# Latent attention unrolled into sixteen steps, and the layer norms rearranged

**Trace summary.** How to read it: one execution, slowest core, us unless ns; L and a number is a source line. 1 busy time by engine, 2 the same in 40 slices (tenths; PEclk the granted TensorE clock), 3 DMA queues, 4 the chain that set the end, 5 groups by cost and what they waited for, 6 DMA issues and landing times.

```text
span 2573.3 us, 29085 instructions
## 1 busy us (share of the span) xinstructions
PE 2472.8 (96%) x11448; PEld 2024.4 (79%) x11448; DVE 1087.6 (42%) x1383; ACT 891.1 (35%) x1403; POOL 188.0 (7%) x252
## 2 busy tenths in 40 slices
PE   7989999999998999998999999999999999999997
PEld 7666788887877888886788888888877787788886
DVE  3443533435564543345545322223245524433334
ACT  3342422323452332234444423332245533522222
POOL 3000500002001300002000000000000001100001
PEclk9899999999998999998999999999999999899999
DMA  5612323232311322232222332222321132232231
GB/s 148 89 49 66 101 96 100 95 98 82 107 42 50 110 87 98 98 98 65 82 65 82 98 98 82 82 82 82 102 67 50 50 98 91 74 105 92 98 98 65
DMA packets 187040, 219.96 MB, mean 85 GB/s; under 512 B 20531, under 2 KB 141568, under 8 KB 186832
## 3 DMA queue, kind: packets, MB, share of 16 engines
q1 hardware_dynamic: 183200, 206.13, 25.3%
q0 software_dynamic: 3760, 12.73, 2.3%
HBM read 213.60 MB, written 5.24 MB: 85 GB/s over the span
## 4 chain that ended last, share of the span: by engine, by line
PE 92%; DVE 4%; ACT 2%; POOL 1%; issue 1%; DMA 0%; SPq 0%; POOLq 0%; ACTq 0%; DVEq 0%
PE A L484 46%; PE B L484 42%; PE C L484 1%; DVE Y L1670 1%; DVE WL L1546 1%; PE C L734 0%; ACT WH L1050 0%; DMA X<-in_x 0%; ACT Y L1143 0%; ACT ar L1053 0%; PE C L959 0%; DVE st L1658 0%; POOL st L2150 0%; PE C L800 0%; POOL st L2136 0%
## 5 line engine op out<-in xcount | busy, mean ns | idle before, releaser
L1546 DVE TENSOR_TENSOR WL<-RAW,WH 128x2048 fp32r<-128x2048 f32 (+1 forms) x197 | 450.4, 2286 | 751.4 <-ACT WH L1050 751.4
L1050 ACT ACTIVATE WH<-RAW 128x2048 fp32r<-128x2048 f32 (+1 forms) x197 | 376.0, 1909 | 667.3 <-PE A L484 601.4
L484 PE MATMUL B<-XH,WH 128*128 128x512 f32 x1360 | 539.2, 396 | 0.8 <-DVE XL L1556 0.8
L484 PE MATMUL B<-XL,WH 128*128 128x512 f32 x1360 | 531.9, 391 | 0.0
L484 PE MATMUL B<-XH,WL 128*128 128x512 f32 x1360 | 531.7, 391 | 0.0
L484 PE MATMUL A<-WH,YH 128*128 128x512 f32 (+1 forms) x976 | 378.0, 387 | 3.4 <-DVE YL L1605 1.8
L484 PE MATMUL A<-WL,YH 128*128 128x512 f32 (+1 forms) x976 | 377.3, 387 | 0.0
L484 PE MATMUL A<-WH,YL 128*128 128x512 f32 (+1 forms) x976 | 377.3, 387 | 0.0
L484 PEld LDWEIGHTS B<-XH,WH 128*128 128x128 f32 x1360 | 257.3, 189 | 69.8 <-issue 15.2
L484 PEld LDWEIGHTS B<-XH,WL 128*128 128x128 f32 x1360 | 256.8, 189 | 54.2
L484 PEld LDWEIGHTS B<-XL,WH 128*128 128x128 f32 x1360 | 257.4, 189 | 52.0
(11 more groups left out here) (274 smaller groups left out, 2149.5 us busy)
## 6 DMA issues: line engine op xcount, KB each, us to landing
RAW<-in_w_in SPq DMA_DIRECT2D x33, 1024.0 KB, 5.2
RAW<-in_mlp_w_up SPq DMA_DIRECT2D x32, 1024.0 KB, 5.4
RAW<-in_mlp_w_down SPq DMA_DIRECT2D x32, 1024.0 KB, 5.0
RAW<-in_w_in SPq DMA_DIRECT2D x48, 512.0 KB, 4.3
RAW<-in_w_ffn_in SPq DMA_DIRECT2D x22, 1024.0 KB, 5.1
RAW<-in_w_ffn_out SPq DMA_DIRECT2D x10, 1024.0 KB, 5.0
RAW<-in_mla_w_o SPq DMA_DIRECT2D x4, 1024.0 KB, 5.0
RAW<-in_swa_w_q SPq DMA_DIRECT2D x4, 1024.0 KB, 4.9
```

The source lines that it names most:

```text
L484: return nc.tensor.matmul(dst, l, r, start=first, stop=last)
L1050: nc.scalar.activation(WH[s][:, 0:n], RAW[s][:, 0:n], ACT.Copy).then_inc(hi_ready, 1)
L1546: tt(WL[s][:, 0:n], RAW[s][:, 0:n], f32(WH[s][:, 0:n]), ALU.subtract).then_inc(lo_ready, 1)
```

**Timings so far.**

| what | value |
| --- | --- |
| median time | 2567.77 us |
| the profiled execution's own time | 2575.09 us |
| its span | 2573.3 us |
| TensorE (PE) matmul busy | 2472.8 us, 96% of the span |
| VectorE (DVE), ScalarE (ACT), GpSimd (POOL) busy | 1087.6, 891.1, 188.0 us |
| TensorE share of the chain that ended last | 92% |
| latent attention, 74 to 224 us: PE, DVE, ACT busy; granted clock | 135.01, 67.30, 59.87 us; 0.94 |
| one pair of heads: 20 transposes into C, busy | 3.0 us |
| layer norm, 617 to 640 us: PE busy; granted clock | 18.24 us of 23.00; 0.86 |
| norm at the entry of the second block, 1175 to 1206 us: PE busy; clock | 19.54 us of 31.00; 0.74 |
| one split of 2048 columns, mean: ACT, DVE | 1909 ns, 2286 ns |

**Task.**

```python
def _layernorm(x, g, b):
    mu = x.mean(-1, keepdims=True)
    var = jnp.square(x - mu).mean(-1, keepdims=True)
    return (x - mu) * lax.rsqrt(var + LN_EPS) * g + b

def _mla(x, w_in, g_q, g_kv, w_uq, w_uk, w_uv, w_o, pos):   # 8 heads
    h = x @ w_in
    c_q = _rmsnorm(h[..., :384], g_q)
    c_kv = _rmsnorm(h[..., 384:640], g_kv)
    k_r = _rope(h[..., 640:], pos)
    q = einsum('bsr,rhd->bshd', c_q, w_uq)                  # 128 + 64 per head
    q_n, q_r = q[..., :128], _rope(q[..., 128:], pos)
    q_lat = einsum('bshn,chn->bshc', q_n, w_uk)
    s = (q_lat . c_kv + q_r . k_r) * (128 + 64) ** -0.5     # causal
    p = softmax(s)
    o = (p @ c_kv) @ w_uv
    return o @ w_o

alpha = 4 ** 0.25
for l in range(2):
    y = _mla(...) if l == 0 else _swa(...)
    x = _layernorm(alpha * x + y, ln_mix_g[l], ln_mix_b[l])
    x = _layernorm(alpha * x + _mlp(x, ...), ln_mlp_g[l], ln_mlp_b[l])
# then: rmsnorm(x) and the second block
```

**Modification.** Latent attention becomes sixteen written-out steps (pair of heads by row block). In step j TensorE transposes the weights of j, makes the scores of j + 2, and runs two of the eight projection "units" of the next pair around the values of j. All units go through one PSUM bank, B[0], and the output through the other, B[1]; queries, keys and values have two buffers. The product with the values is made block by block, 128 columns each, not in rows of up to 512. The chunk with queries and keys now comes ahead of the one with the values, whose split takes 512 columns in place of 2048.

In the layer norms VectorE subtracts the mean and applies the gain in one pass, before the deviation is known; ScalarE takes the square root and VectorE its reciprocal; ScalarE's copy with that scale feeds the transposes. The split of the chunk for the next stage moves on VectorE behind the last tile's norm. GpSimd adds only the bias, four passes per norm; the passes that multiplied by alpha are gone, and VectorE's first addition in the MLP takes the factor. For the first norm of each layer these passes wait until the MLP's first chunk is done.

```diff
     ("in", 4, 2, 2, 7, 1, 0),
-    ("pair", 8, 12, 32, 32, 4, 0),
+    ("pair", 8, 8, 0, 32, 0, 0),
     ("wo0", 4, 3, 2, 2, 2, 0),
...
+    def columns(c):
+
+        p = c - BASE["pair"][0] if isinstance(c, int) else -1
+        return 4 * QR if isinstance(c, int) and c < 2 else 512 if 0 <= p < 8 and p % 2 else CH
...
-    M_QN, M_KN, M_QR, M_V = cut(0, 2, S), cut(1024, 2, S), cut(2048, S), cut(2560, T, 256)
-    M_P, M_PT, M_T, M_KR = cut(3584, 2, 1280), cut(6144, T, S), cut(8192, 2, S), cut(9216, S)
+    M_QN, M_KN = [cut(1024 * z, 2, S) for z in range(2)], [cut(2048 + 1024 * z, 2, S) for z in range(2)]
+    M_QR, M_P = [cut(4096 + 512 * z, S) for z in range(2)], [cut(5120 + 1024 * z, 2, S) for z in range(2)]
+    M_V = [Y[:, z, :].rearrange("p (t n) -> p t n", t=T) for z in range(2)]
+    M_PT = Y[:, 2, :].rearrange("p (h n) -> p h n", h=2)
+    M_T, M_KR = cut(8192, 2, S), cut(9216, S)
+    PAIRS, PAIR_STEPS, PAIR_UNITS = 4, 16, 8
...
-        with sp.Fori(0, 4) as i:
+        with sp.Fori(0, PAIRS) as i:
             s = slot(c0)
-            load(c0 + 2 * i, s, (grid(RAW[s], 2, 256), w_uv[:, :, ds(i * 256, 256)]))
-            s = slot(c0 + 1)
             g, hw, half = grid(RAW[s], 3, 512), NOPE + ROPE, ROPE // 2
-            load(c0 + 1 + 2 * i, s,
+            load(c0 + 2 * i, s,
                  *[(g[:, :, 128 * h:128 * h + 128], w_uq[:, :, ds(i * (2 * hw) + hw * h, NOPE)]) for h in range(2)],
                  *[(g[:, :, 256 + 64 * h:256 + 64 * h + 64], w_uq[:, :, ds(i * (2 * hw) + hw * h + NOPE, ROPE)]) for h in range(2)],
                  *[(g[:, :, 384 + 64 * h + half * q:384 + 64 * h + half * q + half],
                     w_uq[:, :, ds(i * (2 * hw) + hw * h + NOPE + half * (1 - q), half)]) for h in range(2) for q in range(2)],
                  (grid(RAW[s], 2, 256, 1536), w_uk[:, :, ds(i * 256, 256)]))
+            s = slot(c0 + 1)
+            load(c0 + 1 + 2 * i, s, (grid(RAW[s], 2, 256), w_uv[:, :, ds(i * 256, 256)]))
...
+        def pair_unit(i, u):
+
+            c = c0 + 2 * i + (1 if u >= 6 else 0)
+            sl = slot(c)
+            if u in (0, 6):
+                pe.wait_ge(lo_ready, c + 1)
+            pe.wait_ge(s_("pair_u"), PAIR_UNITS * i + u)
+            if u >= 6:
+                wh, wl = grid(WH[sl], 2, 256), grid(WL[sl], 2, 256)
+                for x in range(2):
+                    t = 2 * (u - 6) + x
+                    for k in range(2):
+                        r = mm3(B[0][:, 256 * x:256 * x + 256], YH[:, 3 + k, tok(t)], YL[:, 3 + k, tok(t)],
+                                wh[:, k, :], wl[:, k, :], k == 0, k == 1)
+            else:
+                keys = u in (2, 3)
+                nk, x0 = (2, 3) if keys else (3, 0)
+                at = P * (u - 2) if keys else P * (u if u < 2 else u - 2)
+                wh, wl = (grid(w[sl], 2, 256, 1536) if keys else grid(w[sl], 3, 512) for w in (WH, WL))
                 for k in range(nk):
-                    r = mm3(B[b][:], wh[:, k, at:at + P], wl[:, k, at:at + P], YH[:, x0 + k, :], YL[:, x0 + k, :], k == 0, k == nk - 1)
-                r.then_inc(chunk_done if u == 5 else s_("pair_f"), 1)
-            for b in range(2):
-                pe.wait_ge(b_free[b], rb // 2 + 4 * i + 2)
-
-            def without_position(h, q):
-                n = (q + 1) * P
-                pe.wait_ge(a_free[q], ra + 3 * i + 1 + h)
-                mm(A[q][:, 0:n], M_QN[:, h, tok(q)], M_KN[:, h, 0:n], True, False)
-                mm(A[q][:, n - P:n], identR[:], causalR[:], False, False)
-
-            def with_position(h, q):
-                n, rows = (q + 1) * P, slice(64 * h, 64 * h + 64)
-                mm(A[q][:, 0:n], M_QR[rows, tok(q)], M_KR[rows, 0:n], False, True).then_inc(s_("pair_s"), 1)
-
-            for q in range(T):
-                without_position(0, q)
-            pe.wait_ge(s_("qr_ready"), i + 1)
-            for q in range(T):
-                with_position(0, q)
-            for q in range(T):
-                without_position(1, q)
-                with_position(1, q)
+                    r = mm3(B[0][:], wh[:, k, at:at + P], wl[:, k, at:at + P], YH[:, x0 + k, :], YL[:, x0 + k, :], k == 0, k == nk - 1)
+            r.then_inc(chunk_done if u in (5, 7) else s_("pair_f"), 1)
...
+        def pair_scores(j):
+
+            i, q, z = j // T, j % T, (j // T) % 2
+            n = (q + 1) * P
+            if q == 0:
+                pe.wait_ge(s_("pair_u"), PAIR_UNITS * i + 6)
+                pe.wait_ge(s_("qr_ready"), i + 1)
+            banks = [2 * (j % 2) + h for h in range(2)]
             for h in range(2):
-                for q in range(T):
-                    u = n0 + 4 * h + q
-                    pe.wait_ge(c_free[u % 2], u // 2 + 4 * i)
-                    pe.wait_ge(s_("pair_p"), 8 * i + 4 * h + q + 1)
-                    for k in range(q + 1):
-                        at = q * (q + 1) // 2 * P + k * P
-                        r = nc.tensor.transpose(C[u % 2][:, tok(k)], M_P[:, h, at:at + P], ident[:])
-                    r.then_inc(s_("pair_t"), 1)
-                for b in range(2):
-                    pe.wait_ge(c_free[b], (n0 + 4 * h + 4 + 1 - b) // 2 + 4 * i)
-                pe.wait_ge(b_free[h], rb // 2 + 4 * i + 3)
-                for k in range(T):
-                    r = mm(B[h][:, k * P:S], M_V[:, k, tok(h)], M_PT[:, k, k * P:S], k == 0, k == T - 1)
-                r.then_inc(s_("pair_o"), 1)
+                pe.wait_ge(a_free[banks[h]], ra + j // 2)
+                mm(A[banks[h]][:, 0:n], M_QN[z][:, h, tok(q)], M_KN[z][:, h, 0:n], True, False)
+                mm(A[banks[h]][:, n - P:n], identR[:], causalR[:], False, False)
+            for h in range(2):
+                rows = slice(64 * h, 64 * h + 64)
+                mm(A[banks[h]][:, 0:n], M_QR[z][rows, tok(q)], M_KR[rows, 0:n], False, True).then_inc(s_("pair_s"), 1)
+
+        def pair_weights(j):
+            q = j % T
+            for h in range(2):
+                u = n0 + 2 * j + h
+                pe.wait_ge(c_free[u % 2], u // 2)
+                pe.wait_ge(s_("pair_p"), 2 * j + h + 1)
+                for k in range(q + 1):
+                    r = nc.tensor.transpose(C[u % 2][:, tok(k)], M_P[j % 2][:, h, tok(k)], ident[:])
+                r.then_inc(s_("pair_t"), 1)
+
+        def pair_values(j):
+            i, q = j // T, j % T
+            if q == 0:
+                pe.wait_ge(s_("pair_u"), PAIR_UNITS * (i + 1))
+            pe.wait_ge(s_("pair_lo"), j)
+            for h in range(2):
+                u = n0 + 2 * j + h
+                pe.wait_ge(c_free[u % 2], u // 2 + 1)
+                for k in range(q + 1):
+                    r = mm(B[1][:, tok(h)], M_V[i % 2][:, k, tok(h)], M_PT[:, h, tok(k)], k == 0, k == q)
+            r.then_inc(s_("pair_o"), 1)
+
+        for u in range(PAIR_UNITS):
+            pair_unit(0, u)
+        for x in range(2):
+            pair_scores(x)
+            for u in (2 * x, 2 * x + 1):
+                pair_unit(1, u)
+        for j in range(PAIR_STEPS):
+            pair_weights(j)
+            if j + 2 < PAIR_STEPS:
+                pair_scores(j + 2)
+            i, u = (j + 6) // T, 2 * ((j + 2) % T)
+            if i < PAIRS:
+                pair_unit(i, u)
+            pair_values(j)
+            if i < PAIRS:
+                pair_unit(i, u + 1)
+        pe.wait_ge(s_("pair_lo"), PAIR_STEPS)
...
-        transposed_tiles("ln0", Y, lambda t: (s_("ln0_g"), t + 1))
+        transposed_tiles("ln0", Y, lambda t: (norm_scaled, norm("ln0", t + 1)))
...
-            n = 4 * QR if c < 2 else CH
+            n = columns(c)
...
+        def pair_unit(i, u):
+
+            wait_unit(act, i, u)
+            if u == 6:
+                x = copy(M_V[i % 2][:, 0:2, :], B[0][:].rearrange("p (t n) -> p t n", t=2))
+            else:
+                x = copy((M_QN, M_KN)[u // 2][i % 2][:, 0, :], B[0][:], 1.0 if u == 0 else MLA_SCALE)
+            x.then_inc(s_("pair_u"), 1)
...
+        def pair_weights(j):
+            u, n = n0 + 2 * j, (j % T + 1) * P
+            act.wait_ge(s_("pair_t"), 2 * j + 1)
+            copy(M_PT[:, 0, 0:n], C[u % 2][:, 0:n]).then_inc(c_free[u % 2], 1)
+
+        def pair_hi(j):
+            i, q = j // T, j % T
+            act.wait_ge(s_("pair_o"), j + 1)
+            copy(XH[:, 2 * i:2 * i + 2, tok(q)], B[1][:, 0:256].rearrange("p (h n) -> p h n", h=2)).then_inc(s_("pair_hi"), 1)
...
+        def deviation(name, t):
+
+            act.wait_ge(norm_stats, norm(name, t + 1))
+            nc.scalar.activation(stat(RS + t), stat(MV + 2 * t + 1), ACT.Sqrt, bias=stat(LN_EPSILON)).then_inc(norm_root, 1)
+
         def normalize(name, t):
 
-            act.wait_ge(norm_root, norm(name, t + 1))
-            nc.scalar.activation(Y[:, t, :], Y[:, t, :], ACT.Identity, scale=stat(RS + t),
-                                 bias=stat(NMR + t)).then_inc(norm_scaled, 1)
...
-        then_rms("pre", lambda t: normalize("ln3", t))
```

(246 more changed lines are left out.)

55 lines of the change are left out of this document (3 added, 52 removed).

**Forecast.** TensorE was taken to bound the kernel, with 92% of the chain. Savings of 6 us in latent attention, 10.5 us at three norms and 5 us at the second block's entry made 21.5 us, so 2546 us, range 2534 to 2558 us.

**Outcome.** New time over old: 0.9959, so close to no change.

The changed kernel took 2558.79 us, the median of 7 runs (2554.61 to 2562.57), against 2568.47 us for the kernel before (7 runs, 2567.61 to 2573.01). The ratio is 0.9959, with a 95% interval of 0.9948 to 0.9970: 10.5 us faster by the ratio, 7.7 to 13.4 us by its interval. Forecast were 21.5 us.

A forecast was written before the change was run, and what follows sets the result against it.

The forecast's parts named there:

- That it is faster, and why TensorE's rests matter: Whole kernel: faster by over 0.2%, chance 0.92; where the change acts, the loss is TensorE's idle time and lower clock.
- the 15.5 us that the forecast put there: Layer norms: 10.5 us saved at three norms plus 5 us at the second block's entry.
- The norm at the second block's entry: Where two norms follow each other: two GpSimd stages and one ScalarE pass leave each tile's chain, saving 5 us.
- at most 20 us of waits are filled, 14 us taken back, 6 left: Latent attention: next pair's projections fill 4.9 us of waits and slow product per pair, at most 20 us; 6 us remain.
- the 11.04 us for a pair's scores: Latent attention: the scores' part, 11.04 us, of a pair's about 32.7 us of work at full clock.
- a product with the values back at the higher clock: Latent attention: first head's product took 4.11 us at the lower clock, counted as 2.42 us at full clock.
- The 14 us taken back, 11 for ramp and drain and 3 for small blocks: Latent attention: losses of 7 us for first eight units, 4 us for last six steps, 3 us for 128-column blocks.
- Three norms at 3.5 us each, 10.5 us: Three layer norms: GpSimd's operations and the second pass go, some VectorE work comes in; 3.5 us saved at each.
- The way to the other side: Latent attention's B[0] makes TensorE wait about 1 us per unit, lower clock following; square roots cost ScalarE: 2575 us; slower 0.03.

The follow-up runs named there:

- second median: The changed kernel timed once more with nothing altered, beside its two halves on one chip: 2556.97 us, ratio 0.9953 to the kernel before.

**Why the prediction was wrong.**

**That it is faster, and why TensorE's rests matter: right.** TensorE holds 91% of the chain that ended last, and both halves act on what interrupts it. Forecast were 2546 us (2534 to 2558); measured were 2558.79 us, just above that range, a gain of 10.5 us by the ratio in place of 21.5.

**The main cause of the measured outcome.** The gain comes for the larger part from the norms, and it is less than half of the 15.5 us that the forecast put there; attention's gain is spent in its own ramp and drain. With the norm half alone the kernel took 2563.34 us, 6.4 us less than before by the ratio; with the attention half alone 2565.90 us, 1.5 us less, and not told apart from nothing (4.4 less to 1.5 more). So of the 11 us that are missing against the forecast, 9.1 are missing at the norms: that term of the sum is the step that failed. The norm at the second block's entry, forecast at 5 us, saved 1.66 us even in the traces, and of the traces' 11.7 us at all four norms the timed runs had 6.4. Attention was forecast at 6 us; next to the new norms it is worth some 4 to 6 us (10.5 and 12.1 us for the whole change, less 6.4), by itself 1.5.

**Attention, "at most 20 us of waits are filled, 14 us taken back, 6 left": the sum comes near, its terms don't.** One pair of heads did become shorter, from 37.57 to 31.77 us, 23.2 us over four pairs. But TensorE's rest in it went only from 3.4 to 1.9 us. Most of the saving, 4.3 us, was TensorE's busy time, 34.13 to 29.87 us. The prediction took the 11.04 us for a pair's scores as fixed. In the new order the position products of both heads, which have 64 rows each and lie on different halves of the array, stand side by side and run at once: four records of 512 columns in 1.13 us, where one head's two records alone take 1.12 us. With each head's product put back beside its own scores, and nothing else changed, a pair took 34.39 us and the kernel 2566.32 us, 7.5 us above the changed kernel's 2558.79 and 9.4 above its second median. So this unforeseen effect, 2.6 us in each pair, is worth as much as attention gained and more. What the prediction counted on, filled waits and a product with the values back at the higher clock, gave the other 3.2 us, 37.57 to 34.39: 12.7 us over four pairs in place of 20, and ramp and drain took it all back. That the traces' 9.3 us (12.7 and 10.5 less 13.9) and the timed 4 to 6 us lie near the forecast's 6 us is luck. Without the side-by-side products the kernel stood 3.0 us above the 2563.34 us of the old loop with new norms.

**The 14 us taken back, 11 for ramp and drain and 3 for small blocks: right in kind, too small.** Ramp and drain together, attention's 155.62 us less four pairs, take 28.5 us where they took 14.7: 13.9 us more in one execution, against 11. In a second execution of the same program attention took 161.49 us, 5.9 us more; 3.7 of these are two of the ramp's projections that ran at the lower clock, 4.15 and 4.21 us in place of 2.34 and 2.35. The prediction named lower clock only on the losing side. It belongs in the sum wherever short rests follow one another. The product with the values in blocks costs about 0.75 us a pair, an estimate: busy time fell by 0.94 us from the old loop's pair to the new order without side-by-side products, where the one product back at the higher clock alone (4.11 to 2.42 us) makes 1.69. Four pairs make the 3 us.

**Three norms at 3.5 us each, 10.5 us: right in the traces, not in the timed runs.** The stretches with the first three norms became 3.35, 3.22 and 3.46 us shorter. GpSimd's operations and its bias pass left the chain. At the norm behind the first MLP the part from the last tile's moments to TensorE's next projection fell from 7.8 to 4.9 us; VectorE's four tiles up to there took 1.2 us more (10.9 us, 9.7 before), each tile's pass with mean and gain now ahead of the next tile; and VectorE began its first addition 1.5 us earlier, since the split of the next chunk moved behind the tiles. That split put back alone cost 5.4 us over all four norms in the trace.

**The norm at the second block's entry, 5 us: too large.** Its stretch, the second MLP included, saved 1.66 us. GpSimd's stages did leave the chain, but VectorE took up most of the time. It works four tiles one after another, with two 1.3 us passes and two reciprocals each, from 1163.01 to 1180.86 us: 17.9 us, against 19.1 us before (1179.79 to 1198.93). The prediction subtracted what left one tile's chain and didn't ask whether VectorE's four tiles in a row were as long.

**From trace to median: a step that was missing.** The traces' four savings make 11.7 us, the timed gain of the norms alone 6.4 us (3.6 to 9.2). Behind the output projection of the latent attention all three traces with old norms have 2348.9 to 2349.3 us. With new norms three traces (the changed kernel twice, the norms alone) have 2338.9 to 2339.3, 10.0 us less, and two more (each head's position product beside its own scores; the split put back) have 2335.5 and 2335.4 us, with a sliding-window attention of 142.33 and 136.34 us in place of 144.7 to 144.9. Executions of one kernel are up to 12 us apart, and traces show where: the unchanged sliding-window attention took 136.3 us at a granted clock of 0.98 in one and 144.8 us at 0.90 in another. The Trainium skill, TensorE: Matmul & The Clock Gate, What's actually happening, says that the same kernel can run a different number of matmuls cold, that is at the lower clock, from run to run; the traces here agree, as those 136.3 and 144.8 us of the same 833 matmuls show. A saving of 5.4 us in the chain, that from the split's place, was not seen in the medians (2558.97 us without it, 2558.79 with it). That shorter norms change how often later stretches get the lower clock would fit both, but with one or two traces of each kernel it is argued, not shown. Why 5 us of the traces' 11.7 are missing from the timed gain stays open.

**The way to the other side, rests of 1 us at each of 32 projections with the lower clock behind them: seen in the ramp, not in the steady pairs.** In the ramp TensorE rested 0.7 to 0.9 us at most projections, and two that ran at the higher clock in one execution ran at the lower in the other. In a steady pair TensorE's waits for the one bank's copies come to 0.6 us over eight projections; 1.3 us more is one wait for a split. ScalarE's change of function for the square roots, 1.28 us before the first norm, ended at 252.65 us, ahead of the first tile's root at 253.79 us, and cost nothing there.

**What to carry to other kernels.**

Before crediting a gain to rests that were filled, split a steady turn into rest, busy time and granted clock in both traces: here three quarters of what a pair of heads saved was busy time. Put matmuls that use different halves of the array's rows next to each other; a change of order alone was worth 7.5 to 9.4 us here. At a chain of small operations count what the engine that takes them over has to do for all tiles in a row, and not only what leaves one tile's chain. An interleaved loop pays for its ramp and drain, so with only four turns the steady saving has to be large, and short rests in the ramp carry the risk of the lower clock on top.

**What the runs showed of the hardware that was not expected.**

Two 64-row matmul groups on partitions 0 to 63 and 64 to 127, into different PSUM banks, ran together in the time of one (1.13 us for both, 1.12 us for one, 512 columns in 32 bits) where they stood next to each other in the program, and one after the other where a 128-row matmul stood between them.

The clock level is not a property of the program: nine matmuls of the same projection, behind the same 0.7 us rest, took 2.34 us in one execution and 4.15 us in the next. An unchanged stage of 833 matmuls took 136.3 or 144.8 us, at a granted clock of 0.98 or 0.90. That spread of 8.5 us is nearly as large as the whole change, so a difference of a few microseconds between the traces of two executions can't be carried over to the medians.
